# Layer 1 attention: values as weights, turned probabilities moving, denominators from the exponentials' sums

### What does this kernel compute?

```python
def masked_softmax(s, mask, sink=None):
    s = jnp.where(mask, s.astype(F32), -jnp.inf)
    m = jnp.max(s, axis=-1, keepdims=True)
    if sink is not None:
        m = jnp.maximum(m, sink)
    m = jnp.where(jnp.isfinite(m), m, 0.0)
    e = jnp.exp(s - m)
    den = jnp.sum(e, axis=-1, keepdims=True)
    if sink is not None:
        den = den + jnp.exp(sink - m)
    return e / jnp.maximum(den, 1e-30)

def banded_attention(q, kv_all, pos0, window, slopes, sinks=None):
    ...
    s = jnp.einsum('bcqgrd,bckgd->bcqgrk', qc, kv[:, :, :, 0]).astype(F32) * (D ** -0.5)
    s = s - slopes[None, None, None, :, :, None] * dist[None, None, :, None, None, :].astype(F32)
    mask = ((dist >= 0) & (dist <= window))[None, None, :, None, None, :] & (pos0 - P + rows >= 0)[None, :, None, None, None, :]
    sk = None if sinks is None else sinks.astype(F32)[None, None, None, :, :, None]
    p = masked_softmax(s, mask, sk)
    o = jnp.einsum('bcqgrk,bckgd->bcqgrd', p.astype(q.dtype), kv[:, :, :, 1])
    return o.reshape(b, L, G, R, D)
```

### What does the change do?

The values become the weights (64 columns per group) and the turned probabilities move (128 columns); the two groups write to the two halves of the output partitions in turn, so the result arrives transposed. The denominators come from the sums that each exponential instruction of ScalarE accumulates. Their reciprocals are spread over the 64 partitions of each group by a product with the identity; ScalarE copies these factors from PSUM, and VectorE multiplies them with the values' product straight into oT1. The copy of values with a column of ones in GpSimd falls away, VectorE does its copy ahead of the scaling, and ScalarE takes the exponentials one step later.

```diff
--- before.py
+++ after.py
L2698 ACT ACTIVATE arena<-arena,small 128x256 f32<-128x256 f32 (+1 forms) x128 | 52.4, 480 | 0.0
...
L1615 ACT ACTIVATION_READ_ACCUMULATOR arena<-arena,small 128x1 f32 x128 | 25.0, 195 | 0.0 -2456,12 +2456,11 L2698 ACT ACTIVATE arena<-arena,small 128x256 f32<-128x256 f32 (+1 forms) x128 | 52.4, 480 | 0.0
...
L1615 ACT ACTIVATION_READ_ACCUMULATOR arena<-arena,small 128x1 f32 x128 | 25.0, 195 | 0.0
         bias1 = at(acc0, 4, 2 * P)
         s1 = [at(h0 + k * 1024, 4, 2 * P) for k in range(3)]
         pt1 = [at(h0 + 3072 + k * 1024, 8, P) for k in range(2)]
-        o1 = [at(h0 + 5120 + k * 256, 4, HD) for k in range(2)]
+        fac1 = [at(h0 + 5120 + k * 256, 2 * P, 1)[:, :, 0] for k in range(2)]
         U1 = [(r, i2) for r in range(R1) for i2 in range(PT // 2)]
         neg1 = [small[:, 16 * k:16 * k + 4] for k in range(3)]
         sink1 = [small[:, 16 * k + 4:16 * k + 8] for k in range(3)]
         den6 = [cst[:, 8 * k:8 * k + 8] for k in range(6)]
-        VB = HD + 1
 
         sd1 = at(h0 + 5632, NB, WIN1 + TS)
         qbd1, pn1 = at(h0 + 7168, NB, P), at(h0 + 7168, NB, P, parts=TS)
L2698 ACT ACTIVATE arena<-arena,small 128x256 f32<-128x256 f32 (+1 forms) x128 | 52.4, 480 | 0.0
...
L1615 ACT ACTIVATION_READ_ACCUMULATOR arena<-arena,small 128x1 f32 x128 | 25.0, 195 | 0.0 -2484,7 +2483,7 L2698 ACT ACTIVATE arena<-arena,small 128x256 f32<-128x256 f32 (+1 forms) x128 | 52.4, 480 | 0.0
...
L1615 ACT ACTIVATION_READ_ACCUMULATOR arena<-arena,small 128x1 f32 x128 | 25.0, 195 | 0.0
         N1 = len(items)
 
         ATTN_END = {"qk": len(UNITS), "exp": 2 * len(UNITS), "pv": len(UNITS), "ot": len(UNITS) // 2,
-                    "oT": len(UNITS) // 2, "o": len(UNITS) // 2}
+                    "oT": len(UNITS) // 2, "o": len(UNITS) // 2, "s": len(UNITS) // 2}
 
         def after_attn(e, name, n):
             e.wait_ge(sem(f"at_{name}"), ATTN_END[name] + n)
L2698 ACT ACTIVATE arena<-arena,small 128x256 f32<-128x256 f32 (+1 forms) x128 | 52.4, 480 | 0.0
...
L1615 ACT ACTIVATION_READ_ACCUMULATOR arena<-arena,small 128x1 f32 x128 | 25.0, 195 | 0.0 -2539,23 +2538,23 L2698 ACT ACTIVATE arena<-arena,small 128x256 f32<-128x256 f32 (+1 forms) x128 | 52.4, 480 | 0.0
...
L1615 ACT ACTIVATION_READ_ACCUMULATOR arena<-arena,small 128x1 f32 x128 | 25.0, 195 | 0.0
                     r, i2 = U1[u]
                     for ii in range(2):
                         pe.wait_ge(sem(f"sw_copied{ii}"), u + 1)
-                    if u == 0:
-                        pe.wait_ge(sem("v1_ones"), 2)
                     if u >= 2:
-                        after_attn(pe, "oT", u - 1)
-                    for k in range(4):
-                        i, g = 2 * i2 + k // 2, k % 2
+                        after_attn(pe, "o", u - 1)
+                    for ii in range(2):
+                        i = 2 * i2 + ii
                         js = (1,) if i == 0 else (0, 1)
                         for j in js:
-                            mm = nc.tensor.matmul(ps[:, 6 + u % 2, k * VB:(k + 1) * VB], pt1[u % 2][:, (k // 2) * 4 + g * 2 + j],
-                                                  kvt1[:, i - 1 + j, g * VA:g * VA + VB], start=j == js[0], stop=j == 1)
+                            for g in range(G):
+                                mm = nc.tensor.matmul(ps[g * HD:(g + 1) * HD, 6 + u % 2, ii * P:(ii + 1) * P],
+                                                      kvt1[:, i - 1 + j, P + g * HD:P + (g + 1) * HD],
+                                                      pt1[u % 2][:, ii * 4 + g * 2 + j], start=j == js[0], stop=j == 1)
                     mm.then_inc(sem("at_pv"), 1)
-                u = unit_at(n - 4)
-                if u is not None:
-                    after_attn(pe, "o", u + 1)
+                    after_attn(pe, "s", u + 1)
                     for ii in range(2):
-                        mm = nc.tensor.transpose(ps[:, 6 + u % 2, ii * P:(ii + 1) * P],
-                                                 o1[u % 2][:, 2 * ii:2 * ii + 2].rearrange("p g e -> p (g e)"), ident[:])
+                        for g in range(G):
+                            k = 2 * ii + g
+                            mm = nc.tensor.matmul(ps[g * HD:(g + 1) * HD, 6 + u % 2, (2 + ii) * P:(3 + ii) * P],
+                                                  den6[u % 6][:, k:k + 1].to_broadcast([P, HD]), ident[:], start=True, stop=True)
                     mm.then_inc(sem("at_ot"), 1)
 
         def sample_pe(pe, kind, to8, bank):
L2698 ACT ACTIVATE arena<-arena,small 128x256 f32<-128x256 f32 (+1 forms) x128 | 52.4, 480 | 0.0
...
L1615 ACT ACTIVATION_READ_ACCUMULATOR arena<-arena,small 128x1 f32 x128 | 25.0, 195 | 0.0 -2599,21 +2598,22 L2698 ACT ACTIVATE arena<-arena,small 128x256 f32<-128x256 f32 (+1 forms) x128 | 52.4, 480 | 0.0
...
L1615 ACT ACTIVATION_READ_ACCUMULATOR arena<-arena,small 128x1 f32 x128 | 25.0, 195 | 0.0
             v, ch = nc.vector, E.chain
             loaded(dve, "bias1_in")
             for n in range(N1 + 4):
-                u = unit_at(n - 4)
-                if u is not None:
-                    after_attn(dve, "pv", u + 1)
-                    dve.wait_ge(sem("sw_den"), u + 1)
-                    dn = den6[u % 6]
-                    got = ps[:, 6 + u % 2, 0:4 * VB].rearrange("p (k e) -> p k e", e=VB)
-                    ch(v.tensor_tensor(dn[:, 0:4], got[:, :, HD], dn[:, 4:8], ALU.add))
-                    ch(v.reciprocal(dn[:, 0:4], dn[:, 0:4]))
-                    if u >= 2:
-                        after_attn(dve, "ot", u - 1)
-                    v.tensor_tensor(o1[u % 2], got[:, :, 0:HD], dn[:, 0:4].unsqueeze(2).to_broadcast([P, 4, HD]), ALU.mult)\
-                        .then_inc(sem("at_o"), 1)
                 u = unit_at(n - 3)
                 if u is not None:
                     swa_copy(dve, v.tensor_copy, u, 0)
+                u = unit_at(n - 4)
+                if u is not None:
+                    r, i2 = U1[u]
+                    after_attn(dve, "pv", u + 1)
+                    after_attn(dve, "oT", u + 1)
+                    v.tensor_tensor(oT1[:, r, 256 * i2:256 * (i2 + 1)], ps[:, 6 + u % 2, 0:256], fac1[u % 2], ALU.mult)\
+                        .then_inc(sem("at_o"), 1)
+                u = unit_at(n - 2)
+                if u is not None:
+                    after_attn(dve, "exp", u + 1)
+                    dn = den6[u % 6]
+                    ch(v.tensor_tensor(dn[:, 0:4], dn[:, 0:4], dn[:, 4:8], ALU.add))
+                    v.reciprocal(dn[:, 0:4], dn[:, 0:4]).then_inc(sem("at_s"), 1)
                 if n == SAMPLE_SUM:
                     m, es, dn = small[:, 48:56], small[:, 56:64], small[:, 8:16]
                     dve.wait_ge(sem("sd_act"), 1)
L2698 ACT ACTIVATE arena<-arena,small 128x256 f32<-128x256 f32 (+1 forms) x128 | 52.4, 480 | 0.0
...
L1615 ACT ACTIVATION_READ_ACCUMULATOR arena<-arena,small 128x1 f32 x128 | 25.0, 195 | 0.0 -2672,45 +2672,40 L2698 ACT ACTIVATE arena<-arena,small 128x256 f32<-128x256 f32 (+1 forms) x128 | 52.4, 480 | 0.0
...
L1615 ACT ACTIVATION_READ_ACCUMULATOR arena<-arena,small 128x1 f32 x128 | 25.0, 195 | 0.0
                 v.tensor_scalar(es, m, -1.0, sink_col[:], ALU.mult, ALU.add).then_inc(sem("sd_dve"), 1)
 
         def swa_act(act, E):
-            for n in range(N1 + 5):
+            for n in range(N1 + 4):
                 u = unit_at(n - 3)
                 if u is not None:
                     swa_copy(act, nc.scalar.copy, u, 1)
-                u = unit_at(n - 5)
+                u = unit_at(n - 4)
                 if u is not None:
-                    r, i2 = U1[u]
                     after_attn(act, "ot", u + 1)
-                    nc.scalar.copy(oT1[:, r, 256 * i2:256 * (i2 + 1)], ps[:, 6 + u % 2, 0:256])\
-                        .then_inc(sem("at_oT"), 1)
+                    if u >= 2:
+                        after_attn(act, "o", u - 1)
+                    nc.scalar.copy(fac1[u % 2], ps[:, 6 + u % 2, 256:512]).then_inc(sem("at_oT"), 1)
                 if n == SAMPLE_EXP:
                     act.wait_ge(sem("sd_pool"), 2)
                     nc.scalar.activation(small[:, 56:64], small[:, 56:64], ACT.Exp)
                     nc.scalar.activation(sd1, sd1, ACT.Exp).then_inc(sem("sd_act"), 1)
-                u = unit_at(n)
+                u = unit_at(n - 1)
                 if u is not None:
                     r, i2 = U1[u]
                     act.wait_ge(sem("sw_m"), u + 1)
                     if u >= 6:
-                        after_attn(act, "o", u - 5)
-                    nc.scalar.activation(den6[u % 6][:, 4:8], sink1[u % 3], ACT.Exp).then_inc(sem("sw_den"), 1)
+                        after_attn(act, "ot", u - 5)
+                    nc.scalar.activation(den6[u % 6][:, 4:8], sink1[u % 3], ACT.Exp)
                     for k in range(4):
                         o = P if i2 == 0 and k < 2 else 0
```

(12 more changed lines are left out.)

### What does the profiler show before the change?

One profiled execution on the slowest core, in us unless ns is written; L12 is line 12 of the kernel. 1 busy time (PEld: TensorE's weight loads), 2 busy tenths in 40 slices (PEclk: granted clock), 3 DMA queues, 4 the chain that ended last, 5 costly groups with the idle time before them and its releaser, 6 DMA issues.

```text
span 2993.8 us, 45190 instructions
## 1 busy us (share of the span) xinstructions
PE 2890.6 (97%) x19163; PEld 2641.9 (88%) x19163; DVE 1033.0 (35%) x2193; ACT 630.1 (21%) x1216; POOL 684.0 (23%) x396
## 2 busy tenths in 40 slices
PE   8899999999979999999999999898999999999998
PEld 6776667666759999999999999877999999999998
DVE  3012246776643422221222251456143222222224
ACT  3012212666532200000000131244120000000004
POOL 1321000111102223222223222105222222223220
PEclk9999999999989999999999999989999999999999
DMA  6555210310423111111111112100111111111111
GB/s 210 172 154 149 75 37 1 105 30 2 135 82 102 43 43 43 43 43 43 51 49 43 43 43 51 35 1 15 43 43 43 43 43 43 56 44 43 43 57 60
DMA packets 208203, 179.76 MB, mean 60 GB/s; under 512 B 36474, under 2 KB 190127, under 8 KB 206386
## 3 DMA queue, kind: packets, MB, share of 16 engines
q1 hardware_dynamic: 202272, 148.79, 16.7%
q0 software_dynamic: 5568, 28.04, 3.2%
q10 hardware_dynamic: 162, 0.04, 0.0%
HBM read 162.44 MB, written 19.51 MB: 61 GB/s over the span
## 4 chain that ended last, share of the span: by engine, by line
PE 90%; DVE 4%; issue 2%; SPq 2%; ACT 1%; DMA 0%; DVEq 0%; ACTq 0%
PE ps L2138 52%; PE ps L598 8%; PE ps L2154 4%; PE ps L2172 4%; PE ps L594 3%; PE ps L1436 2%; PE ps L726 2%; PE ps L1449 2%; PE ps L2550 2%; PE ps L1472 2%; SPq L1762 2%; PE ps L2781 1%; PE ps L2534 1%; PE ps L2413 1%; PE ps L1093 1%
## 5 line engine op out<-in xcount | busy, mean ns | idle before, releaser
L2138 PE MATMUL ps<-spot,w_hi 128*128 128x368 f32 (+1 forms) x6156 | 1184.7, 327 | 1.4 <-DVE arena L2263 0.7
L2138 PEld LDWEIGHTS ps<-spot,w_hi 128*128 128x128 f32 x6156 | 1034.9, 188 | 2.3 <-DVE arena L2263 1.3
L2138 PE MATMUL ps<-spot,w_lo 128*128 128x368 f32 (+1 forms) x3132 | 685.7, 327 | 0.0
L2138 PEld LDWEIGHTS ps<-spot,w_lo 128*128 128x128 f32 x3132 | 537.0, 188 | 0.0
L2114 POOL CAST w_hi<-arena 128x2048 fp32r<-128x2048 f32 x79 | 154.4, 1954 | 1372.8 <-DMA arena<-in_w_gate_up 761.0
L2115 POOL TENSOR_TENSOR w_lo<-arena,w_hi 128x2048 fp32r<-128x2048 f32 x78 | 363.1, 4655 | 6.2
L2263 DVE TENSOR_TENSOR arena<-arena,ps 128x368 f32<-128x368 f32 (+1 forms) x312 | 147.2, 527 | 425.7 <-PE ps L2138 353.0
L598 PE MATMUL ps<-arena 128*128 128x368 f32 (+1 forms) x768 | 242.0, 474 | 1.5 <-DVE arena L1264 1.5
L2354 ACT ACTIVATE arena<-arena 128x1088 f32<-128x1088 f32 x44 | 49.0, 1113 | 831.4 <-DVEq L2370 831.4
L598 PEld LDWEIGHTS ps<-arena 128*128 128x128 f32 x768 | 145.2, 192 | 87.8 <-issue 3.8
L2374 DVE TENSOR_TENSOR arena<-arena,ps 128x368 f32<-128x368 f32 x132 | 62.4, 528 | 443.4 <-PE ps L2138 438.3
(11 more groups left out here) (456 smaller groups left out, 3132.2 us busy)
## 6 DMA issues: line engine op xcount, KB each, us to landing
arena<-in_w_gate_up SPq DMA_DIRECT2D x88, 512.0 KB, 4.7
arena<-in_w_down SPq DMA_DIRECT2D x22, 1024.0 KB, 4.9
arena<-in_cache_nsa_cmp_kv SPq DMA_DIRECT2D x128, 128.0 KB, 2.2
arena<-in_cache_nsa_slc_kv SPq DMA_DIRECT2D x128, 128.0 KB, 2.5
arena<-in_w_in_even SPq DMA_DIRECT2D x9, 1024.0 KB, 6.1
x_spill<-arena POOLq DMA_DIRECT2D x1, 4352.0 KB, 12.9
arena<-in_x_prompt SPq DMA_DIRECT2D x8, 512.0 KB, 6.7
arena<-in_cmp_w_k POOLq DMA_DIRECT2D x8, 512.0 KB, 7.1
```

The costliest lines, as they stand in the source:

```text
L2138: mm = nc.tensor.matmul(ps[:, 3 * s + j, 0:b - a], w, x[:, a:b], start=m == 0, stop=m == len(order) - 1)
```

### How fast was the old version?

| | |
|---|---|
| median of 3 runs | 3003.97 us (2996.24 to 3012.39) |
| the profiled execution | 2995.59 us, span 2993.8 us |
| TensorE matmul busy | 2890.6 us (97%) |
| VectorE busy | 1033.0 us (35%) |
| ScalarE busy | 630.1 us (21%) |
| granted TensorE clock, mean | 0.983 |
| layer 1 attention | 1908 to 2088 us of the span |
| L2550 value products, busy | 64.9 us in 480 instructions |
| scores (L2517) and turns (L2534) of one unit in a quiet stretch | 1.06 us each |
| four exponentials of one unit (L2698) | 1.69 us |
| copies of one unit in ScalarE (L2596, L2683), mean | 0.567 and 0.367 us |
| L2557 transposes of the result, busy | 13.7 us in 64 instructions |

### Did it help?

Change in run time: -1.3%.

The changed kernel took 2966.9 us (median of 4 runs, 2963.98 to 2971.51) against 3003.7 us before (median of 4 runs). The ratio is 0.9873, with a 95% interval of 0.9854 to 0.9892: about 37 us faster.

The account below looks back on a forecast made before the run. It took the bound to be a chain through TensorE's turns and value products and VectorE's copy behind scaling, then ScalarE: period 4.4 to about 3.9 us, 32 x 0.5 = 16 us off, giving 2988 us, range 2972 to 3004.

Parts of the forecast that it names:

- The change gives TensorE less to do: Layer 1 attention: 16 value products 0.93 us instead of 1.75, factors at most 0.61 against 0.22; net 0.4 to 0.5 less per unit.
- a period from 4.4 to about 3.9, 32 units, 16 us: Prompt part of layer 1 attention: each unit 0.5 us shorter, 32 x 0.5 = 16 us, all on the path.
- one loop (copy, turn, values, scaling, on VectorE): Layer 1 attention: VectorE's copy stands behind scaling that waits for value products; copying first cuts this, VectorE's work stays near 3.4 us.
- its slow case: Layer 1 attention: a unit takes 4.6 us, TensorE's clock is lowered more often, near 3015 us; slower by over 0.5%: chance 0.09.
- its fast one: Whole kernel: expected 2988 us through the shorter layer 1 attention units; faster by over 0.5%: chance 0.50.
- The sample steps between units keep their waits: Layer 1 attention, sample group's steps between the prompt units: waits unchanged, no gain counted.
- What limits next is ScalarE: Layer 1 attention: four exponentials with sums 2.4 to 2.7 us; with two copies and the sink's exponential 3.7 to 4.0 per unit.
- The way to the other side: Layer 1 attention: exponentials with sums and new three-engine waits outweigh cheaper values, 4.6 us per unit, near 3015; slower chance 0.09.

### Why was the prediction wrong?

**Main cause.** The 37 us come from the order of the steps, above all from the exponentials taken one step later in ScalarE, together with VectorE's copy ahead of its scaling. With these two shifts alone, and the value products, denominators and transposes of before, the kernel took 2971.2 us against 3004.9 (ratio 0.9888); the whole change took 2966.9 (ratio 0.9873). The intervals of the two ratios overlap, so what the new products add, some 4 us, is not established. With the exponentials put back in the changed kernel it took 3024.6 us, more than the kernel before. No run has the new products with both lists in their old order.

**"The change gives TensorE less to do"** was right, and nearly to size. The value products of a unit take 1.02 us against 1.75 (0.93 had been estimated), the factors 0.44 against 0.22. It was also right that this comes from two output halves at once: with the same instructions grouped by half, value products and factors together take 1.95 us in place of 1.46, and the kernel 2976.1. The Trainium skill says in "TensorE: Matmul & The Clock Gate", Part 3, that matmuls placed in different column groups of the array run concurrently, and reports 2.38 times for three narrow ones. Here the 16 value products gain 1.51 / 1.02 = 1.5 times by alternating between two halves, over an order in which the halves still overlap in part. But this saving hardly reached the end. In the stage (the layer 1 attention, from its first score product to the first product of the output projection) TensorE's busy time falls from 136.6 us (both shifts, old products) to 125.0 (all of the change), while the time in which it isn't busy rises from 9.3 to 17.7, most of it spent waiting for VectorE's copy of the turned probabilities (15.8 us).

One of these waits, the longest, is a cost that the change brought and the prediction did not have. VectorE adds the sink's part to the four sums of a unit (L2615). This addition of 128x4 reads SBUF alone, where before one of its inputs lay in PSUM (L2608). It took 0.15 us in most units of the changed kernel, but once this (start us, us):

```profile
2045.29 4.52 POOL L2115 TENSOR_TENSOR w_lo<-arena,w_hi 128x2048 fp32r<-128x2048 f32 x1
2045.44 4.38 DVE L2615 TENSOR_TENSOR cst<-cst 128x4 f32<-128x4 f32 x1
...
2050.68 0.69 PE L2548 MATMUL ps<-arena 128*64 128x128 f32 x4 [3.62 <-DVE arena L2595]
```

It ended with GpSimd's instruction, VectorE's copy came behind it, and TensorE waited 3.62 us. The other three kernels with the new products each have such an addition too, of 2.09 to 4.48 us beside the same GpSimd instruction; in the kernel before none of the 32 took more than 0.164. No run took this wait away.

**The step that failed is the sum: a period from 4.4 to about 3.9, 32 units, 16 us, priced from a quiet stretch at full clock.** The stage lost 36.7 us. The saving of a quiet unit was put at 0.5 us and measured 0.87 (4.42 to 3.55), since ScalarE did not limit; the rest of the stage, and the clock, were put at nothing. Behind these sizes stand two holes.

First, it took one loop (copy, turn, values, scaling, on VectorE) for the brake and never priced the other part of the change, the exponentials one step later. There were two brakes. ScalarE's copy of the turned probabilities stood behind the exponentials of a later unit, which wait for that unit's scores. With VectorE's order changed alone the kernel took 3002.4 us, as before: TensorE's turns waited less for VectorE's copy (2.6 us in place of 11.5) and more for ScalarE's (5.9 in place of 3.2). With ScalarE's order changed alone it took 2986.1, with both 2971.2. The Trainium skill states, in "PSUM — Partial Sum Buffer", section "Engine vs sequencer instructions", that the queues of ScalarE, VectorE and GpSimd are strictly first in, first out. These runs agree, since moving one group of instructions within ScalarE's list, with no work added or taken, is worth 58 us in the changed kernel.

Second, the clock was left out of the sum; the prediction let it fall further in its slow case, but not rise in its fast one. The stage of the kernel before had a granted clock of 0.90 over 179.4 us, with 0.74 from 1940 to 1980. With both shifts in order, and every product as before, the stage took 145.9 us at a clock of 1.00: TensorE's same 1,129 instructions took 136.6 us busy instead of 155.0, and the time in which it was not busy fell from 24.4 to 9.3. So 18.4 of the 33.5 us are clock and 15.1 are waits. The exponentials' shift alone already gives 16.4 us of the clock's part, with only 4.1 us less of waiting. With the exponentials put back in the changed kernel the clock fell to 0.87. What a low stretch costs is seen in one row of the kernel with VectorE's order changed alone: 16 value products took 3.31 us in place of 1.74, at a granted clock of 0.50. The Trainium skill describes two levels of the clock, 1.2 and 2.4 GHz, in "TensorE: Matmul & The Clock Gate", Part 1. This factor of 1.9 agrees.

**"The sample steps between units keep their waits"** was wrong as well. The quiet units give 4.42 - 3.55 = 0.87 us each, 28 us if all 32 had been quiet ones (an estimate); by subtraction some 9 us more come from the stretches around the sample group's steps: of 1940 to 1980 the clock was 0.74 before, and 0.93 and 0.99 in its two halves after.

**"What limits next is ScalarE"** was wrong. In quiet stretches TensorE limits, with 3.55 us per unit and no wait. Four exponentials with sums were put at 2.4 to 2.7 us, from a reading of the sum of 0.195 us added to each; they take 1.97, because the reading overlaps the next exponential. ScalarE then needs about 3.1 us per unit (1.97, copies of 0.57 and 0.37, 0.21 for the sink). With these copies and the sink the prediction's own terms add up to 3.55 to 3.85 us, not to 3.7 to 4.0.

**The way to the other side**, new waits between three engines and a lowered clock, at 3015 us, was a real one: it is what the changed kernel does without the exponentials' shift (3024.6 us). The change held the remedy for the wait that it made, and the prediction had read the diff without seeing this.

**Why the clock came back with the exponentials' place.** It did not follow the sum of TensorE's waits. The three kernels with the exponentials in their old place had 0.90, 0.90 and 0.87 in the stage, all others 0.97 to 1.00, though TensorE was not busy for 19.9 us with VectorE's order changed alone (clock 0.90) and for 29.2 us in the changed kernel with VectorE's old order (clock 0.99). Over the whole kernel it was 0.979 to 0.984 in each of 47 executions of the three, and 0.984 to 0.989 in each of 27 of the other five. What the three share are single long waits of the value products, which the profile puts down to issue. In the kernel before there are two, of 2.65 and 2.29 us; with VectorE's order changed alone the same two, of 2.65 and 2.30; with the exponentials put back in the changed kernel six, of 0.52 to 5.20. The rows around the first in the kernel before say what ended it (timeline of ScalarE, then of TensorE):

```profile
1943.53 1.69 ACT L2698 ACTIVATE arena<-arena,small 128x256 f32<-128x256 f32 x4
1945.13 0.56 ACT L2596 COPY arena<-ps 128x512 f32<-128x512 f32 x1
...
1945.79 3.65 PE L2550 MATMUL ps<-arena 128*128 128x65 f32 x16 [2.65 <-issue]
```

The exponentials, which had waited for a later unit's row maxima, stood ahead of ScalarE's copy, and the value products start 0.1 us after that copy ends. Then 16 of them take 3.65 us at a granted clock of 0.50. The second wait has the same rows. With the exponentials one step later these waits are gone, no wait between units is longer than 1.8 us, and the clock is 0.99. So the second brake brings both, the waits for ScalarE and, by the run that moved the exponentials alone, 16.4 of the 18.4 us of the clock. What stays open is which waits the clock answers to. The changed kernel stood still for 2.6 us at 1938.9 and kept 1.00 for the next 13 us. The clock of the kernel before fell behind a wait of 1.8 us at 1963.5, and the kernel with the exponentials alone moved kept 1.00 behind one as long at 1965.0.

### What carries over to other kernels?

In a pipeline over several engines, each with its own list of steps, write down for each engine which instruction stands ahead of the one that the busiest engine waits for, and what that instruction waits for in its turn; close the loops and divide by the number of units that they span. Removing one loop may show nothing while a second of about the same length stands, so price them together, and price a move of a group of instructions by a step as a change of its own. Read the granted clock of the stage beside the waits, and look at the longest single waits and not only at their sum: here the clock was worth as much as the waits were.

### What did the runs show of the hardware?

- An exponential over 128x256 with its sum starts 0.49 us after the one before it, without sums 0.40. The reading of the sum shows as 189 ns but costs about 0.09.
- With 64 columns of weights and 128 moving columns the value products took 0.064 us an instruction with the output halves alternating: pairs start 0.006 us apart, and 0.109 from pair to pair. Within one half they start 0.11 apart, as the old ones with 128 columns of weights and 65 moving did (0.112). One alone has a duration of 0.27 us in the records, so only the spacing tells.
- An addition of 128x4 in VectorE with both inputs in SBUF takes 0.15 us, but took 4.38 us beside a GpSimd subtraction of 128x2048 and ended with it. With one input in PSUM it never took more than 0.164.
- The granted clock of the stage did not follow the total of TensorE's waits: 24.4 us not busy at 0.90 (before), 20.3 at 0.99 (exponentials later), 29.2 at 0.99 (changed kernel, scaling first), 19.9 at 0.90 (VectorE's copy first alone), 52.5 at 0.87 (changed kernel, exponentials put back). A wait of 2.65 us was followed by a granted clock of 0.50.
